# A 512-column first product in each feed-forward step, with half of its output overwritten

**Profiler page.** How to read it: one execution, slowest core, us unless ns; L and a number is a source line. 1 busy time by engine, 2 the same in 40 slices (tenths; PEclk the granted TensorE clock), 3 DMA queues, 4 the chain that set the end, 5 groups by cost and what they waited for, 6 DMA issues and landing times.

```text
span 1573.1 us, 30181 instructions
## 1 busy us (share of the span) xinstructions
PE 1546.2 (98%) x12792; PEld 1498.9 (95%) x12792; DVE 1146.3 (73%) x1382; ACT 909.9 (58%) x1213; POOL 158.5 (10%) x91
## 2 busy tenths in 40 slices
PE   7999999999999999999999999999999999999998
PEld 7899999999999999899899999999889899999998
DVE  6768777888977788678458875678767647776666
ACT  6566545698666556456564744456645655644444
POOL 0211211100012110000031100010000013011010
PEclk9999999999999999999999999999999999999999
DMA  9345555444456545424245555544532334555552
GB/s 314 127 142 186 188 189 185 164 161 160 170 179 210 182 170 188 143 99 135 81 153 176 188 187 187 187 161 161 176 137 90 110 112 161 188 188 199 178 187 78
DMA packets 38412, 258.73 MB, mean 164 GB/s; under 512 B 4768, under 2 KB 5408, under 8 KB 7840
## 3 DMA queue, kind: packets, MB, share of 16 engines
q1 hardware_dynamic: 37872, 255.33, 47.1%
q10 hardware_dynamic: 432, 1.84, 0.3%
HBM read 256.10 MB, written 1.05 MB: 163 GB/s over the span
## 4 chain that ended last, share of the span: by engine, by line
PE 82%; issue 11%; ACT 3%; DVE 2%; POOL 1%; DMA 0%; SPq 0%; POOLq 0%; ACTq 0%; DVEq 0%
PE bank L1710 25%; PE bank L1711 24%; PE bank L1712 24%; PE bank L2018 3%; PE bank L1971 3%; PE bank L1990 2%; ACT w_hi L483 1%; PE bank L1941 1%; PE bank L1914 1%; DVE w_lo L990 1%; POOL y_lo L1632 0%; DMA x<-XT 0%; DVE h_lo L1005 0%; ACT h_hi L503 0%; ACT sq L641 0%
## 5 line engine op out<-in xcount | busy, mean ns | idle before, releaser
L1710 PE MATMUL bank<-h_hi,w_hi 128*128 128x256 f32 x2640 | 752.9, 285 | 12.4 <-DVE h_lo L1005 9.4
L1711 PE MATMUL bank<-h_lo,w_hi 128*128 128x256 f32 x2640 | 743.1, 281 | 0.0
L1712 PE MATMUL bank<-h_hi,w_lo 128*128 128x256 f32 x2640 | 742.3, 281 | 0.0
L990 DVE TENSOR_TENSOR w_lo<-raw,w_hi 128x2048 fp32r<-128x2048 f32 x237 | 550.7, 2326 | 171.3 <-ACT w_hi L483 170.5
L483 ACT ACTIVATE w_hi<-raw 128x2048 fp32r<-128x2048 f32 x237 | 452.9, 1912 | 239.9 <-PE bank L1712 239.9
L1710 PEld LDWEIGHTS bank<-h_hi,w_hi 128*128 128x128 f32 x2640 | 497.6, 189 | 24.6 <-issue 21.0
L1712 PEld LDWEIGHTS bank<-h_hi,w_lo 128*128 128x128 f32 x2640 | 501.0, 190 | 0.0
L1711 PEld LDWEIGHTS bank<-h_lo,w_hi 128*128 128x128 f32 x2640 | 497.2, 188 | 0.3
L1710 PE MATMUL bank<-y_hi,w_hi 128*128 128x256 f32 x1040 | 296.3, 285 | 7.0 <-POOL y_lo L1632 4.9
L1711 PE MATMUL bank<-y_lo,w_hi 128*128 128x256 f32 x1040 | 292.9, 282 | 0.0
L1712 PE MATMUL bank<-y_hi,w_lo 128*128 128x256 f32 x1040 | 292.7, 281 | 0.0
(11 more groups left out here) (227 smaller groups left out, 1343.4 us busy)
## 6 DMA issues: line engine op xcount, KB each, us to landing
raw<-W SPq DMA_DIRECT2D x237, 1024.0 KB, 4.9
raw<-W SPq DMA_DIRECT2D x4, 512.0 KB, 7.0
wide<-RW ACTq DMA_DIRECT2D x1, 1280.0 KB, 7.7
x<-XT SPq DMA_DIRECT2D x4, 256.0 KB, 6.1
OUT<-x SPq DMA_DIRECT2D x4, 256.0 KB, 2.0
wide<-CON SPq DMA_DIRECT2D x1, 768.0 KB, 9.3
val<-PE_T ACTq DMA_DIRECT2D x2, 256.0 KB, 2.7
vec<-VEC SPq DMA_DIRECT2D x1, 390.0 KB, 5.2
```

The source lines that it names most:

```text
L990: V.tensor_tensor(w_lo[:, n0 % NW], raw[:, n0 % NRAW], w_hi[:, n0 % NW].bitcast(F32), ALU.subtract)\
L1710: T.matmul(out, w[0], a[0], start=start, stop=False, **kw)
L1711: T.matmul(out, w[0], a[1], start=False, stop=False, **kw)
L1712: return T.matmul(out, w[1], a[0], start=False, stop=stop, **kw)
```

**Starting point.**

| | before |
|---|---|
| median of three runs | 1573.08 us |
| lowest and highest | 1568.65 and 1574.53 us |
| the profiled execution: span | 1573.1 us |
| PE busy | 1546.2 us, 98%, 12792 products |
| PEld (weight loads, overlap PE) busy | 1498.9 us, 95% |
| DVE (VectorE) busy | 1146.3 us, 73% |
| ACT (ScalarE) busy | 909.9 us, 58% |
| POOL (GpSimd) busy | 158.5 us, 10% |
| mean granted clock of TensorE | 0.997 of full speed |
| read from HBM | 256.10 MB, 163 GB/s over the span |

**Reference program.**

```python
D_MODEL, SEQ, D_FF = 1024, 256, 2816

def conv_ffn(h, w_in, conv_w, conv_b, w_out):          # first block, twice
    z = causal_dwconv(h @ w_in, conv_w, conv_b)
    u, g = jnp.split(z, 2, axis=-1)
    return (jax.nn.gelu(g) * u) @ w_out

...
    # second block, twice
    h = rms_norm_2(x, g_ffn)
    a = depthwise_conv(h @ w_ffn_gate, conv_w, conv_b)
    x = x + (jax.nn.gelu(a) * (h @ w_ffn_up)) @ w_ffn_down
```

**Modification.** In every step but the first of a feed-forward stage, the first column tile of the first unit is computed by a new function `wide_start` instead of `column_tile`. Its very first product (block k = 0, high with high) takes 512 columns: `pair(h_hi, 0)` is `h_hi` of blocks 0 and 1 side by side, written over the whole bank with `start=True`. Columns 0 to 255 are what tile 0 needs. Columns 256 to 511 are of no use; tile 1 starts there with `start=True` afterwards and overwrites them. The other 47 products of the unit, their order and all waits stay.

```diff
@@ -1724,6 +1724,18 @@
                     m = three(out, cols(n, k * 256 + t * 128, 128), (h_hi[:, k], h_lo[:, k]), k == 0, k == 7)
                 return m
 
+            def wide_start(n, out):
+
+                for k in range(8):
+                    w = cols(n, k * 256, 128)
+                    if k:
+                        m = three(out[:, 0:S], w, (h_hi[:, k], h_lo[:, k]), False, k == 7, skip_group_check=True)
+                    else:
+
+                        T.matmul(out[:], w[0], pair(h_hi, 0), start=True, stop=False, skip_group_check=True)
+                        T.matmul(out[:, 0:S], w[0], h_lo[:, 0], start=False, stop=False, skip_group_check=True)
+                        T.matmul(out[:, 0:S], w[1], h_hi[:, 0], start=False, stop=False, skip_group_check=True)
+
             def token_tile(n, kt, c0, w, out):
 
                 for k in range(8):
@@ -1839,7 +1851,7 @@
                                 pe.wait_ge(sems["cvu"], plus(FF_STEPS * causals.index(s) + s0 - 1, i, 2))
                             else:
                                 pe.wait_ge(sems["cvg"], done(-1))
-                        column_tile(u, 0, ba[:, 0:S])
+                        wide_start(u, ba)
                         column_tile(u, 1, ba[:, S:2 * S]).then_inc(sems["w_used"], 1)
                     else:
                         first_unit(s, ba)
```

**Effect.** Change in run time: +0.23%.

| | before | after |
|---|---|---|
| median, 22 runs each | 1573.20 us | 1575.83 us |
| lowest and highest | 1568.59 and 1576.15 us | 1574.61 and 1581.00 us |
| span of the profiled execution | 1573.1 us | 1574.2 us |

The ratio after to before is 1.0023, interval 1.0016 to 1.0030: slower by 2.5 to 4.7 us, 3.6 us in the middle. (The ratio compares the means of the runs; the two medians are 2.6 us apart.) The change is small, but clear of the scatter.

A forecast was written before the change was run, and what follows sets the result against it. The prediction took TensorE itself as the bound: 4.7 us of added columns less 0.3 us absorbed in waits gave +4.4 us, 1573.1 + 4.4 = 1577.5 us, with a range of 1573.5 to 1581.5 us.

The forecast's parts named there:

- One wide product adds 0.118 us: In steps 1 to 10 of four feed-forward stages, each 512-column product adds 0.118 us, 40 times: 4.7 us.
- The wide product breaks the flow and adds 0.22 us each, 1582 us: Each of 40 wide products has 0.34 us to its successor, adding 0.22 us: 1582 us; slower by over 0.5%: chance 0.14.
- Waits take back 0.3 us: In a stage's first steps PE idles for y_lo; this hides the addition of perhaps one step per stage: 0.3 us.
- The clock is not held back here: In slices inside two feed-forward stages PE is busy at granted clock 1.00, so a busier array could not pay.
- Nothing at the start of a step can be gained or lost but columns: A gain needs gaps at step starts for the wide product to fill; none seen; faster by over 0.5%: chance 0.04.

**Why the prediction came out right, and what it did not see.**

The forecast was 1577.5 us, 4.4 us slower, by 40 times the extra time of a 512-column product less a little hidden in waits. Measured were 1575.8 us and a ratio of 1.0023, 2.5 to 4.7 us slower. **The main cause of the slower time is the 256 extra columns that each of the 40 products streams on TensorE, which is busy without a gap in most of these steps**: 0.127 us each by the distance from step to step (17.040 us before, 17.167 after), 5.1 us in all, of which 3.9 us reach the ends of the stages. With the new function kept and its first product narrow again, the kernel took 1570.5 us against 1569.8 us before on the same chip, and steps that don't wait took 17.04 us.

- *One wide product adds 0.118 us.* Right. A middle step grew by 0.127 us with one, and by 0.47 us, 0.117 each, in a kernel with four wide products a step, which took 1586.8 us. (The pitch was rightly read, though the stretch it was read from, 162.29 to 163.00 us, has seven starts and not six.) The Trainium skill ("TensorE: Matmul & The Clock Gate", Back-to-back issue gap) gives the gap of an isolated product at full clock, not that of a stream of weight loads and products like this one, as the columns at 2.4 GHz plus 2.5 ns; by it 256 more columns would be 0.107 us, an estimate from that page. The traces show 0.117 to 0.127 us, and the measurement decides.
- *The wide product breaks the flow and adds 0.22 us each, 1582 us.* This did not come. The distance behind it is 0.23 to 0.24 us in 39 of 40 cases. With the wide product split into two of 256 columns a step also grew by 0.12 us, so width has no price of its own.
- *Waits take back 0.3 us.* Mis-sized: they took back 1.1 us, nine steps of the 40. One step in each stage, which the prediction names, would by its own 0.118 us already be 0.47 us and not 0.3. Step 1 of each stage was hidden, as it said. But so was step 10 in the first two, and in the second stage five of ten steps passed nothing on, because there TensorE waits for `y_lo`, which GpSimd makes, in later steps too. The rows that the prediction used for this ended at 300 us and covered the first stage only.
- *The clock is not held back here.* True in the two slices that were read, not for the whole run. In the profiled execution before it fell to half behind the wait at 132 us and again at 1154 us; together the kernel after gained 3.2 us in these stretches, and so the two profiles are about 1 us apart and not 3.9. It was not only chance: with the wide product, or its split form, in all 40 steps, 32 of 46 executions had a mean granted clock of 0.999 or more; before, with the product narrow, and with it wide in one step a stage it was 5 of 84 (on one chip alone, 18 of 24 against 1 of 37). And it can be seen in the times: of the changed kernel's 22, the 14 at a mean clock of 1.000 took 1574.6 to 1576.2 us, the eight at 0.995 to 0.998 took 1577.5 to 1581.0 us. So the added columns did give something back, against the prediction. Why added columns in the steps keep the clock up at 1154 us, outside them, no run isolates.
- *Nothing at the start of a step can be gained or lost but columns.* Here the prediction had a hole. The stream of 256-column products has two paces at full clock, 0.1183 and 0.1155 us. The faster one began behind a wait, a short hold of the stream or products of another kind, though not behind each, and in two traces, with the product narrow and with it wide only in step 1, it lasted from 132 to 287 us and saved 0.40 us a step. It ended at the next wide product in all four cases where one followed: at 137.8 and, in a second trace, 1384.6 us in the changed kernel, at 893.2 and 1383.4 us with the wide product only in step 2. Once it ended likewise at the pair of 256-column products that replaced the wide one, so the width alone is not what ends it. With the wide product only in step 1, ahead of the wait, the pace lasted to 287 us, and the median was 1570.4 us, against 1573.0 us with it only in step 2. That the lost pace makes this difference in the medians is argued from one trace of each form, not shown. The kernel before took 1560.6 to 1576.4 us over the chips used; with all 40 steps changed no execution came under 1574 us. On the chip where the kernel before often ran low (median 1569.8 us) the same change read 1.0055, 7.7 us between the medians.

The forecast was therefore right by its main term, while two terms that it did not have, a clock kept up and a pace lost, went opposite ways. On the chip of the first comparison what was left of them is small beside the columns (3.6 us measured, 3.9 us from columns in one pair of traces). That the total came so near the forecast is in part luck: on another chip it was 7.7 us. How large each is over many executions is not settled. The traces show them one execution at a time, and what starts the faster pace, and what in a wide or an added product ends it, is open.

**What to carry to other kernels.**

On an engine that is busy from end to end, added columns cost their pitch wherever no wait follows, so look for the waits in every stage and not in one. Read the pitch from start to start, over whole steps: a difference of 3 ns a product is invisible in the durations and was 0.4 us a step here. When a kernel scatters by more than the change is worth, compare also the lowest times and the granted clocks of its runs, since a change can shift how often a slow or quick stretch occurs.

**What the runs showed of the hardware.**

- Two paces of the same stream of 128 x 256 products at a granted clock of 1.00: 0.1183 us and 0.1155 us a product, the faster lasting from a few microseconds to 155 us. The Trainium skill's formula for an isolated product ("TensorE: Matmul & The Clock Gate", Back-to-back issue gap) gives one value at full clock, 0.109 us for 256 columns (an estimate from the page), under both.
- At half clock the same products came 0.213 us apart, here six of them in 1.28 us, before:

```profile
134.04 0.41 PE L1710 MATMUL bank<-y_hi,w_hi 128*128 128x256 f32 x1
...
135.32 0.42 PE L1710 MATMUL bank<-y_hi,w_hi 128*128 128x256 f32 x1
```

  That is 256 columns at 1.2 GHz, as the Trainium skill says ("TensorE: Matmul & The Clock Gate", "Wait — 56ns, not 53.3ns?"); the trace agrees. So at the lower of the two clock levels a product costs 0.095 us more than the 0.118 us it costs at the higher, not its own length again.
- Two traces, the kernel before and the form with the wide product only in step 2, have a fall just behind 1.83 and 1.84 us of idle PE near 132 us. Such a wait alone does not bring it: with the product narrow PE idled 1.84 us there, and in the changed kernel 1.72 us, and both kept their clock.
